# Two column blocks of the attention projections in one pass, and both turns of heads at the tile's end

### What is the reference?

```python
h = rms_norm(x, norm_gain) * (1 + scale[:, None]) + shift[:, None]
proj = h @ w_in
qa, ka, va, ga, qr, kr, vr, gr = jnp.split(proj, list(np.cumsum(sizes)[:-1]), axis=-1)  # 8 x 512 columns
...
qa = rms_norm(to_heads(qa, NA_HEADS), na_q_gain) * (NA_HEAD_DIM ** -0.5)
ka = rms_norm(to_heads(ka, NA_HEADS), na_k_gain)
na = neighborhood_attention(qa, ka, to_heads(va, NA_HEADS), na_rpb)
na = na.transpose(0, 2, 1, 3).reshape(B, T, NA_WIDTH) * jax.nn.silu(ga)
```

### Which lines change?

`project_two` computes two column blocks in one pass: for each 128-row part of h and each of the three products it issues one record for bank n and one for bank n + 1. The tile's loop calls it for blocks 0 and 1 and for blocks 2 and 3. The wait for `qk_normed` now asks for both blocks of the tile before, and the wait for `vg_made` likewise. The turn of the q heads moves from behind block 2 to the tile's end, in front of the turn of the k heads.

```diff
+    def project_two(self, par, n, by_halves=None):
+
+        for k in range(KB):
+            if by_halves is not None and k % 4 == 0:
+                by_halves.wait_ge(self.w.lo_made, 2 * (n + 1) + k // 4 + 1)
+            for j, (h, w) in enumerate([(self.h_hi, self.w.hi), (self.h_hi, self.w.lo), (self.h_lo, self.w.hi)]):
+                for m in (n, n + 1):
+                    last = self.nc.tensor.matmul(self.banks[m][:], h[:, par, k, :], w[:, m, k, :],
+                                                 start=(k == 0 and j == 0), stop=(k == KB - 1 and j == 2))
+                    if k == KB - 1 and j == 2:
+                        last.then_inc(self.projected, 1)
...
                     pe.wait_ge(f.h_split, t + 1)
-                    for n in range(4):
-                        if n < 2:
-                            at_least(pe, qk_normed, 2 * t + n - 1)
-                        else:
-                            at_least(pe, vg_made, 2 * t + n - 3)
-                        product.project(par, n, pe if first else None)
-                        if n == 1 and not (last and par == 1):
-                            f.spread_rstd(pe, t + 1)
-                        if n == 2:
-                            turn_heads(t, 0)
+                    at_least(pe, qk_normed, 2 * t)
+                    product.project_two(par, 0, pe if first else None)
+                    if not (last and par == 1):
+                        f.spread_rstd(pe, t + 1)
+                    at_least(pe, vg_made, 2 * t)
+                    product.project_two(par, 2, pe if first else None)
+                    turn_heads(t, 0)
                     turn_heads(t, 1)
```

### Where does the old version spend its time?

One profiled execution on the slowest core, in us unless ns is written; L12 is line 12 of the kernel. 1 busy time (PEld: TensorE's weight loads), 2 busy tenths in 40 slices (PEclk: granted clock), 3 DMA queues, 4 the chain that ended last, 5 costly groups with the idle time before them and its releaser, 6 DMA issues.

```text
span 3039.7 us, 49906 instructions
## 1 busy us (share of the span) xinstructions
PE 2962.8 (97%) x16640; PEld 2488.1 (82%) x16640; DVE 1459.2 (48%) x3182; ACT 879.0 (29%) x1912; POOL 577.3 (19%) x632
## 2 busy tenths in 40 slices
PE   6999999999999899999999999999999989999999
PEld 3888888888887688888888888887888877888887
DVE  5333333333434433333333333335777776777775
ACT  3223223223223111111111111114787771111111
POOL 1111111111111470000000000002334333333331
PEclk8999999999999999999999999999999999999999
DMA  7444444454456852122221222218899965555554
GB/s 294 143 152 148 144 157 145 142 162 145 140 164 234 306 167 85 69 81 84 80 85 67 82 82 82 82 71 240 243 286 288 274 208 186 205 201 199 200 203 140
DMA packets 208784, 491.13 MB, mean 162 GB/s; under 512 B 23286, under 2 KB 85750, under 8 KB 204188
## 3 DMA queue, kind: packets, MB, share of 16 engines
q1 hardware_dynamic: 199419, 463.16, 46.1%
q0 software_dynamic: 9280, 26.91, 2.8%
HBM read 306.83 MB, written 191.00 MB: 164 GB/s over the span
## 4 chain that ended last, share of the span: by engine, by line
PE 63%; issue 1%; ACT 1%; DMA 1%; DVE 1%; SPq 0%; POOL 0%; ACTq 0%; DVEq 0%
PE proj L340 28%; PE t_bank L1808 7%; PE t_bank L1528 4%; PE o_bank L1545 4%; PE s_bank L1808 4%; PE o_bank L1808 4%; PE s_bank L1518 4%; PE r_kv L1079 2%; PE s_bank L1798 1%; PE s_bank L1790 1%; PE r_so L1089 1%; PE r_so L1088 1%; PE r_so L1066 1%; PE r_qkT L1058 1%; DMA bias_table<-tables_d 1%
## 5 line engine op out<-in xcount | busy, mean ns | idle before, releaser
L340 PE MATMUL proj<-w_att_hi,a_h_hi 128*128 128x512 f32 x2560 | 1025.0, 400 | 14.3 <-DVE a_h_lo L441 8.0
L340 PE MATMUL proj<-w_att_hi,a_h_lo 128*128 128x512 f32 x2560 | 1002.3, 392 | 0.0
L340 PE MATMUL proj<-w_att_lo,a_h_hi 128*128 128x512 f32 x2560 | 1000.6, 391 | 0.0
L340 PEld LDWEIGHTS proj<-w_att_hi,a_h_hi 128*128 128x128 f32 x2560 | 483.5, 189 | 108.1 <-DVE a_h_lo L441 8.0
L340 PEld LDWEIGHTS proj<-w_att_hi,a_h_lo 128*128 128x128 f32 x2560 | 482.1, 188 | 103.0
L340 PEld LDWEIGHTS proj<-w_att_lo,a_h_hi 128*128 128x128 f32 x2560 | 483.7, 189 | 92.7
L1324 POOL CAST q_block<-q_strip 128x512 fp32r<-128x512 f32 x80 | 52.0, 649 | 1195.6 <-DMA q_strip<-q_d 956.6
L1362 ACT ACTIVATE probs<-biased,neg_max 128x360 f32<-128x360 f32 (+3 forms) x320 | 217.9, 683 | 77.4 <-DVE neg_max L1428 77.0
L572 POOL TENSOR_TENSOR qk_stat<-qk_stat,minus_half 128x8 f32<-128x8 f32 x80 | 131.3, 1642 | 527.1 <-DVE qk_stat L666 527.1
L980 DVE TENSOR_TENSOR weighted<-r_so,within 128x512 f32<-128x512 f32 x40 | 27.7, 692 | 400.6 <-PE r_so L1066 400.6
L928 ACT ACTIVATE raw<-proj 128x512 f32<-128x512 f32 x80 | 47.7, 597 | 446.6 <-PE proj L340 446.6
(11 more groups left out here) (165 smaller groups left out, 4363.4 us busy)
## 6 DMA issues: line engine op xcount, KB each, us to landing
k_strip<-kT_d SPq DMA_DIRECT2D x12, 1920.0 KB, 17.1
a_x<-in_x SPq DMA_DIRECT2D x40, 512.0 KB, 4.4
a_xT<-in_xT SPq DMA_DIRECT2D x40, 512.0 KB, 5.1
h_d<-a_h_hi SPq DMA_DIRECT2D x40, 512.0 KB, 2.7
h_d<-a_h_lo SPq DMA_DIRECT2D x40, 512.0 KB, 3.5
kT_d<-k_parts SPq DMA_DIRECT2D x80, 256.0 KB, 3.5
q_strip<-q_d SPq DMA_DIRECT2D x40, 512.0 KB, 7.1
o_x<-in_x SPq DMA_DIRECT2D x40, 512.0 KB, 4.4
```

What stands on the lines that cost most here:

```text
L340: last = self.nc.tensor.matmul(bank, h[:, par, k, :], w[:, n, k, :], start=(k == 0 and j == 0), stop=(k == KB - 1 and j == 2))
```

### What were the times without the change?

| | us |
|---|---|
| median of 3 runs | 3036.75 |
| lowest and highest run | 3035.91, 3046.22 |
| span of the profiled execution | 3039.7 |
| TensorE matmuls, busy | 2962.8 (97%) |
| TensorE weight loads, busy | 2488.1 (82%) |
| VectorE, busy | 1459.2 (48%) |
| ScalarE, busy | 879.0 (29%) |
| GpSimd, busy | 577.3 (19%) |

### Faster or slower?

New time over old: 1.0217, so slower.

| | before | after |
|---|---|---|
| median of the runs, us (4 each) | 3037.49 | 3105.61 |
| lowest and highest run, us | 3035.91, 3046.22 | 3103.90, 3107.63 |
| span of the profiled execution, us | 3039.7 | 3102.8 |

The changed kernel is slower by 68.1 us: ratio 1.0217, 95% interval 1.0203 to 1.0232. Its profiled execution took 3104.62 us, with a span of 3102.8 us.

The account below looks back on a forecast made before the run. TensorE set the pace before; after, a 24.66 us tile loop through VectorE would outlast its 22.97 us. Waits of 66 us plus 5 us at the ends gave 3037 + 71 = 3108 us; predicted 3107, range 3088 to 3124 us.

Parts of the forecast that it names:

- TensorE's own work stays the same: Attention stage, TensorE: the change removes no record and no weight load, so the same work per tile, 22.97 us.
- The loop's sum: Attention stage, tile to tile through VectorE: 10.97 + 4.16 + 9.43 us plus 0.1 us handover, 24.66 us against TensorE's 22.97.
- TensorE waits 1.7 us in 39 tiles, 66 us: Attention stage, TensorE: it waits 1.7 us in each of 39 tiles because the loop outlasts its tile, 66 us.
- The link that was named: VectorE's queue in the attention stage: the next tile's `norm_x`, started at 292.85 us before, must now wait for the first head norm.
- 5 us more at the two ends of the stage: Attention stage's ends: more records behind the first tile's last weight part, retention weights' first load waiting for block 0; 5 us.
- The way to the other side: Attention stage: alternating banks close the record gap, VectorE's chain is over 1 us shorter; about 2997 us; chance of faster 0.03.

### Why was the prediction right?

The prediction was 3107 us, and 3105.6 us were measured. The main cause of the slowdown is that block 0 (the query heads), computed in one pass with block 1, can be squared only 11.05 instead of 5.83 us into the tile. The head norms and the next tile's h, which share the queues of VectorE, GpSimd and ScalarE, then form a loop of 24.7 us a tile, longer than the 22.97 us that TensorE needs, and TensorE waits 1.7 us in each tile. Pairing blocks 0 and 1 alone took 3109.8 us; pairing blocks 2 and 3 alone, with both turns at the tile's end, took 3041.9 us, beside 3038.4 us for the kernel before. And with the pairing kept, moving GpSimd's copy of the next tile's scale and shift ahead of the two roots of the head norms brought the kernel to 3038.0 us. So the time is lost in the order of work on those three engines, not in TensorE's own work.

Point by point:

- TensorE's own work stays the same. Right: records still start 0.227 us apart, there are still 16640 weight loads for 16640 matmuls, and with the copy moved the tile takes 22.95 us. The Trainium skill, in "TensorE: Matmul & The Clock Gate", section "Step-by-step: what each phase is for", says that separate weight loads let one load weights once and multiply repeatedly; this program loads them for every record, in the new order too.
- The loop's sum, added up from rows of the kernel before: 10.97 us to block 0's square, 4.16 us for the first head norm, 9.43 us from `norm_x` to the end of `split_h`, with 0.1 us of handover 24.66 us. Measured: 11.05, 4.16, 9.42 and 0.14 us, less 0.08 us of overlap, 24.69 us. It could be this close because every term was a stretch of the old trace whose inside the change left alone.
- TensorE waits 1.7 us in 39 tiles, 66 us. Measured: 65.9 us between `norm_x` of the second tile and of the last, 1.73 us for each of 38 tiles.
- The link that was named, `norm_x` waiting for the first head norm, was only half of the mechanism. Put ahead of that norm, `norm_x` was done 6.3 us before the modulation could start, and the kernel still took 3101.6 us. With the copy moved instead, `norm_x` still started only as that norm ended, and the cost was gone. What holds the modulation is the copy on GpSimd, in line behind the second norm's root. By its place this copy of 0.20 us, which depends on neither norm, costs the changed kernel 67.6 us (3105.6 - 3038.0). The Trainium skill, in "PSUM — Partial Sum Buffer", section "Engine vs sequencer instructions", says that the queues of ScalarE, VectorE and GpSimd are strictly first in, first out; the trace agrees, with the copy starting at 313.96 us, as the root ahead of it ends (listed to 314.02).
- The same wait stood in the kernel before, where it cost nothing: `norm_x` ended at 294.07 us, and ScalarE's modulation started at 296.93.

```profile
296.93 3.19 ACT L428 ACTIVATE a_h_full<-a_h_full,a_mod_now 128x128 f32<-128x128 f32 x8 [3.79 <-POOL a_mod_now L414]
```

The prediction's 9.43 us from `norm_x` to the end of `split_h` contained this wait without naming it, so the sum was right, but a remedy built on the named link alone would have failed. That the hidden wait kept its length was not argued, and in that the prediction was lucky: in both kernels VectorE takes up the second norm's sum right behind `norm_x`, 1.14 us after its start before (292.85 to 293.99 us) and 1.12 us after (310.19 to 311.31 us).

- 5 us more at the two ends of the stage was over-sized: the traces show about 1 us. The first tile's records start 2.4 us later, but the next tile's factor is spread by TensorE at the same time, since VectorE's preparation of the weights is what it waits for in both kernels. From TensorE's timelines, before and then after:

```profile
42.93 0.79 PE L340 MATMUL proj<-w_att_hi,a_h_hi 128*128 128x512 f32 x1 [7.96 <-DVE a_h_lo L441]
...
60.85 0.49 PE L421 MATMUL a_rstd<-a_diagonal,a_ones 128*128 128x128 f32 x2 [4.36 <-DVE a_diagonal L402]
```

```profile
45.32 1.19 PE L352 MATMUL proj<-w_att_hi,a_h_hi 128*128 128x512 f32 x2 [10.26 <-DVE w_att_lo L290]
...
60.55 0.49 PE L434 MATMUL a_rstd<-a_diagonal,a_ones 128*128 128x128 f32 x2 [2.36 <-DVE a_diagonal L415]
```

At the stage's end the last tile's `norm_x` and the start of the last retention weights' low part on VectorE lie 62.6 us apart before (936.01 to 998.63) and 64.2 us after (1001.59 to 1065.75), 1.5 us more; with 0.3 us less up to the second tile's `norm_x` that makes 1.2 us. Even that is not clear of noise: with the copy moved the same stretch took 63.4 us, and with blocks 2 and 3 alone in one pass 66.6 us. With 1 us in place of 5 the sum would have been 3104 us, and the changed kernel's runs, 3103.9 to 3107.6 us, cannot tell it from the 3107 us. The profiled spans differ by 63.1 us only, because what follows that stretch, which the change does not touch, took 2041.1 us in the one execution and 2037.1 us in the other; over the traces of all kernels here it lies between 2035.3 and 2044.1 us.

- The way to the other side, that alternating banks close the gap between records, did not come about: records start 0.227 us apart in both kernels. The 40 us put on it were not worked out from any row, and no run shows such a gain.

### What carries over to other kernels?

A producer that fills two outputs in turn finishes both at the end: the first consumer loses its head start, here 5.2 us. What counts of it is what the idle time on the way does not take up: in the kernel before, VectorE stood idle for 1.5 us ahead of `norm_x`, and h lay ready for 2.0 us before TensorE took it, which leaves the 1.7 us a tile. When an engine's results feed its own next tile through other engines, add up the whole loop from old trace rows and compare it with the engine's own tile; the longer of the two sets the pace. Then look inside the loop for an instruction that only stands in line, and move that one: here moving a 0.20 us copy gave back the full cost, while moving `norm_x` on VectorE gave back 4 us.

### What did the runs show of the hardware?

TensorE's waits of 1.4 us in every tile of 24.7 us left its granted clock at 1.00 in each stretch of 150 us from 150 to 900 us, so the cost was the wait alone. Writing to two PSUM banks in turn, record by record, neither helped nor hurt: these 128x512 records start 0.227 us apart in either order.
